# A gated delta rule on unnormalised queries and keys: the norms as factors of a row

### Which function is being tuned?

```python
def l2_normalize(x):
    return x * lax.rsqrt(jnp.sum(x * x, axis=-1, keepdims=True) + EPS)

def gdn_direction(q, k, v, beta, g):            # chunks of 64 tokens
    ...
    decay = jnp.exp(jnp.where(incl, gc[..., :, None] - gc[..., None, :], -jnp.inf))
    kb = kc * bc[..., None]
    lower = jnp.where(strict, jnp.einsum("nbhid,nbhjd->nbhij", kb, kc) * decay, 0.0)
    rhs = jnp.concatenate([vc * bc[..., None], kb * jnp.exp(gc)[..., None]], axis=-1)
    sol = lax.linalg.triangular_solve(lower + eye, rhs, left_side=True, lower=True)
    u, w = sol[..., :GDN_HD], sol[..., GDN_HD:]
    def step(state, inp):
        qi, ki, ui, wi, gi, di = inp
        v_new = ui - jnp.einsum("bhcd,bhde->bhce", wi, state)
        scores = jnp.einsum("bhqd,bhkd->bhqk", qi, ki) * di
        out = (jnp.einsum("bhcd,bhde->bhce", qi * jnp.exp(gi)[..., None], state)
               + jnp.einsum("bhqk,bhke->bhqe", scores, v_new))
        g_last = gi[..., -1:]
        state = (state * jnp.exp(g_last)[..., None]
                 + jnp.einsum("bhcd,bhce->bhde", ki * jnp.exp(g_last - gi)[..., None], v_new))
        return state, out
    ...

def gdn_branch(q, k, v, z, a_f, b_f, a_b, b_b, conv_w, a_log, dt_bias, norm_g):
    qkv = jax.nn.silu(centred_depthwise_conv(jnp.concatenate([q, k, v], axis=-1), conv_w))
    ...
    q = l2_normalize(q.reshape(shp)) * (GDN_HD ** -0.5)
    k = l2_normalize(k.reshape(shp))
    ...
    o = o_f + o_b                               # the tokens forwards and backwards
    o = o * lax.rsqrt(jnp.mean(o * o, axis=-1, keepdims=True) + EPS) * norm_g.astype(F32)
    return o.reshape(bsz, seq, BRANCH_W).astype(z.dtype) * jax.nn.silu(z)
```

### Which lines change?

Queries and keys are no longer normalised. The output of the convolution, with channels on the partitions, is used as it is in place of the turned normalised rows, so that the transposes back (`features`) and their copies go away. One set of norms for queries and keys together is made behind the values' taps. The keys' norms enter the step factors, the values (`VS`, scaled by step factor and norm) and the factor of the old state (`NEGS`); the queries' norms enter the last normalisation of the result. The inverse is no longer scaled by the step factor at its end. The transposes of the cumulated rows move behind a chunk of the next projection. Five of the eight operations on the retention's masks move into the levels of the inverse and the scan, and the masks' Exp to the end of the scan. The weights of the scan are split in halves at other places. The second visit of a chunk's output goes to a buffer of its own, and the two are added after the scan.

```diff
-        cvp = [V(8192), V(9216), V(10240)]
-        squares, qn = V(11264, 2048), V(13312)
+        cvp = [qnT, knT, V(10240)]
+        squares = V(12288, 2048)
...
# TensorE
                 def cumulated():
-                    c.wait("feat_read")
+                    c.wait("sq_ready")
...
-                gemm(D, (512,), ("evac_act",), inside={(0, 2): first_turn, (0, 3): small_turned(16), (1, 3): first_back})
-                gemm(D, (512,), ("evac_act",), inside={(0, 1): second_turn, (1, 0): first_features, (1, 1): cumulated,
-                                                       (1, 3): back_and_rows})
-                prepare(2)
+                gemm(D, (512,), ("evac_act",), inside={(0, 2): first_turn, (1, 0): small_turned(16), (1, 3): first_back})
+                gemm(D, (512,), ("evac_act",), inside={(0, 1): second_turn, (1, 1): cumulated, (1, 3): second_back})
+                prepare(1)
+                cumulated_rows()
+                prepare(1)
                 c.wait("cum_t_read")
                 turn(2)
-                prepare(3)
-                c.wait("qk_ready")
-                features(kn, 2)
-                prepare(3)
-                c.wait("feat_read")
+                prepare(6)
+                c.wait("sq_ready")
+                c.wait("kn_ready")
                 turn_back(2)
...
                 c.wait("inv_scaled")
+                c.wait("vs_ready", 4)
...
# ScalarE
-                features(qnT, 0)
                 convolved(1)
                 square(1)
+                for m in range(M):
+                    last = act.activation(kn[:, 512 * m:512 * m + 512], ps[:, 2 + m, :], ACT.Copy)
+                last.then_inc(sem["kn_ready"], 1)
...
-                features(knT, 2)
...
-                c.wait("mask_arg")
-                act.activation(MASKS, MASKS, ACT.Exp).then_inc(sem["mask_ready"], 1)
                 prepare(4)
                 act.activation(DELTA_Z, DELTA_Z, ACT.Silu).then_inc(sem["delta_z_ready"], 1)
+                c.wait("norms_ready")
                 for level in range(5):
                     prepare(1)
+                    if level < 4:
+                        t, d = ((0, 0), (1, 0), (2, 1), (3, 1))[level]
+                        m, r = scan_chunk(t, d)
+                        for h in range(NH):
+                            v, o = VS[half(r), t, h * P:(h + 1) * P], 8 * m + 4 * d + h
+                            last = act.activation(v, v, ACT.Copy, scale=BETA_NK[half(r), o:o + 1])
+                        last.then_inc(sem["vs_ready"], 1)
                     prepare(1)
...
-                c.wait("o_ready", 4)
+                c.wait("o_sum")
                 act.activation(Lm, o_acc, ACT.Square).then_inc(sem["sq_done"], 1)
+                c.wait("mask_arg")
+                act.activation(MASKS, MASKS, ACT.Exp).then_inc(sem["mask_ready"], 1)
...
# VectorE
-                normalized(0, qn)
+                def norms():
+                    c.wait("sq_ready", 2)
+                    c.step(dve.tensor_reduce(NORMS, squares.rearrange("p (k e) -> p k e", e=HD), AX.X, ALU.add))
+                    prepare(4)
+                    rstd_of(NORMS, 1.0)
+                    c.step(ts(NQ, NQ, HD ** -0.5, None, ALU.mult))
+                    tt(NQ2, NQ, NQ, ALU.mult)
...
+                    c.step(tt(by_direction(BETA_NK), by_direction(BETA), k_norms, ALU.mult))
+                    c.sig(tt(by_direction(BETA_NK2), by_direction(BETA_NK), k_norms, ALU.mult), "norms_ready")
...
                 pump(st.used + 4)
-                normalized(1, kn)
                 gemm(D, (512,), ("evac_act",), ahead=2)
                 later_taps(2)
-                prepare(7)
+                norms()
+                prepare(3)
...
-                    last = dve.tensor_copy(VS[half(r), t, :], ps[half(r), 2 + m, :])
+                    last = tt(heads(VS[half(r), t, :]), heads(ps[half(r), 2 + m, :]), over(BETA_NK[half(r), o:o + 4], P),
+                              ALU.mult)
...
-                retention_masks(l)
+                for h in range(3):
+                    last = retention_mask(h)
+                c.step(last)
...
                 c.sig(last, "low_ready")
-                prepare(4)
...
                 c.step(tt(XT3, XT3, times(MASK["eye"], 16), ALU.add))
+                prepare(4)
                 prepare(4, 0)
                 for i, s in enumerate((2, 4, 8, 16, 32)):
...
                     if s < 32:
                         c.wait("inv_y")
                         c.sig(tt(X3, X3, x_term, ALU.add), "inv_x")
                         c.wait("inv_yt")
                         c.step(tt(XT3, XT3, xt_term, ALU.add))
+                        c.step(both_ways(i - 1) if i else retention_mask(3))
...
-                tt(TB3[:, 0:4, :], XT5[:, 0, 0], over(BETAJ[:, 0:4], CHUNK), ALU.mult)
...
-                for g in range(2):
-                    q = slice(8 + 4 * g, 12 + 4 * g)
-                    last = tt(TB3[:, q, :], X5[:, g, 1], over(BETAJ[:, q], CHUNK), ALU.mult)
-                c.sig(last, "inv_scaled")
-                prepare(1)
-                prepare(1)
+                c.sig(dve.tensor_copy(TB3[:, 4:8, :], ps[:, 1, 0:256].rearrange("p (q f) -> p q f", f=CHUNK)),
+                      "inv_scaled")
...
-                    if t >= 2:
-                        for d in range(2):
-                            m, r = scan_chunk(t, d)
-                            last = tt(OT[half(r), :], OT[half(r), :], O3[half(r), m, :], ALU.add)
-                        c.step(last)
+                    if t:
+                        half_unit(0)
...
             def delta_result():
+                c.sig(tt(o_acc, o_acc, X_, ALU.add), "o_sum")
...
-                head_rstd(Lm, HD, STATS)
+                c.step(dve.tensor_reduce(STATS, Lm.rearrange("p (k e) -> p k e", e=HD), AX.X, ALU.add))
+                c.step(tt(STATS, STATS, NQ2, ALU.mult))
+                rstd_of(STATS, HD)
+                c.step(tt(STATS, STATS, NQ, ALU.mult))
```

More of the change, by code:

```diff
@@ L277, in program @@
             "ot_ready", "out_landed", "out_read", "ov_done", "params_landed", "params_used", "probs_ready",
-            "probs_t", "probs_t_read", "product_sq", "qk_done", "qk_ready", "qs_done", "r_ready", "rec_out",
+            "o_sum", "norms_ready", "kn_ready", "vs_ready", "probs_t", "probs_t_read", "product_sq", "qk_done", "qs_done", "r_ready", "rec_out",
             "rope_done", "row_done", "rs_ready", "rv_ready", "sc_masked", "sc_ready", "small_done",
@@ L382, in program @@
         QS = sm[:, 616:632]
+        NORMS, NQ, NK = sm[:, 680:696], sm[:, 680:688], sm[:, 688:696]
+        NQ2, BETA_NK, BETA_NK2 = sm[:, 696:704], sm[:, 704:720], sm[:, 720:736]
         SAB, SG, SCUM = sm[:, 40:88], sm[:, 88:136], sm[:, 136:184]
@@ L732, in turn_back @@
                     last.then_inc(sem["back_tr"], 1)
[L734 to L741, removed]
                 def first_turn():
@@ L774, in first_back, with second_back @@
                     turn_back(0)
-                def first_features():
-                    c.wait("qk_ready")
-                    features(qn, 0)
-                def back_and_rows():
+                def second_back():
                     c.wait("conv_read")
                     turn_back(1)
-                    cumulated_rows()
                 gemm(D, (512,), ("evac_act",), head=True, first_at=(4,) if l else None)
                 small_gemm(16)
-                gemm(D, (512,), ("evac_act",), inside={(0, 2): first_turn, (0, 3): small_turned(16), (1, 3): first_back})
-                gemm(D, (512,), ("evac_act",), inside={(0, 1): second_turn, (1, 0): first_features, (1, 1): cumulated,
-                                                       (1, 3): back_and_rows})
-                prepare(2)
+                gemm(D, (512,), ("evac_act",), inside={(0, 2): first_turn, (1, 0): small_turned(16), (1, 3): first_back})
[3 more added lines that the diff above has]
+                prepare(1)
                 c.wait("cum_t_read")
@@ L1464, in convolved @@
                     act.activation(cvp[t], cvp[t], ACT.Silu).then_inc(sem["conv_act"], 1)
[L1466 to L1469, removed]
                 gemm(D, (512,), ("evac_act",), read(0))
@@ L2088, in _, with retention_mask, both_ways @@
             G = V(13824)
-            def head_rstd(src, n, dst):
-                c.step(dve.tensor_reduce(dst, src.rearrange("p (k e) -> p k e", e=HD), AX.X, ALU.add))
-                rstd_of(dst, n)
             ret_qk_read = [0]
-            def retention_masks(l):
-                dve.wait_ge(sem["dist_landed"], 16 * (l + 1))
+            def retention_mask(h):
                 RD = DIST.rearrange("p (s n) -> p s n", s=2)
-                for h in range(NH):
-                    last = ts(MASKS[:, 512 * h:512 * h + 512], RD[:, 0, :], LAM[:, h:h + 1], None, ALU.mult)
-                c.step(last)
[L2104 to L2107, removed]
```

(77 more changed lines are left out.)

### Where does the old version spend its time?

One profiled execution on the slowest core, in us unless ns is written; L12 is line 12 of the kernel. 1 busy time (PEld: TensorE's weight loads), 2 busy tenths in 40 slices (PEclk: granted clock), 3 DMA queues, 4 the chain that ended last, 5 costly groups with the idle time before them and its releaser, 6 DMA issues.

```text
span 1719.1 us, 24757 instructions
## 1 busy us (share of the span) xinstructions
PE 1684.0 (98%) x10226; PEld 1386.9 (81%) x10226; DVE 1159.8 (67%) x1833; ACT 951.4 (55%) x1475; POOL 10.1 (1%) x22
## 2 busy tenths in 40 slices
PE   8999999999999999999999999999999999999998
PEld 6777888877778887888888888888888888878886
DVE  6976885679688667555686467655575556885554
ACT  7734644477155446444566767544464456974443
POOL 0000000000000000000000000000000000000000
PEclk9999999999999999999999999999999999999999
DMA  6322445542234555555644325555555555445543
GB/s 246 137 76 99 166 150 199 181 172 99 82 140 149 193 185 185 193 184 183 221 170 160 122 103 189 216 195 185 207 196 184 196 201 203 147 171 184 194 175 146
DMA packets 41872, 291.70 MB, mean 170 GB/s; under 512 B 4672, under 2 KB 4928, under 8 KB 7712
## 3 DMA queue, kind: packets, MB, share of 16 engines
q1 hardware_dynamic: 39312, 280.68, 45.0%
q0 software_dynamic: 2304, 8.91, 1.5%
q10 hardware_dynamic: 144, 0.52, 0.1%
HBM read 289.05 MB, written 1.05 MB: 169 GB/s over the span
## 4 chain that ended last, share of the span: by engine, by line
PE 81%; DVE 12%; ACT 3%; issue 2%; DMA 1%; SPq 0%; DVEq 0%; ACTq 0%
PE pg L476 24%; PE pg L478 24%; PE pg L477 24%; DVE wl L1967 3%; PE ps L845 2%; PE ps L664 2%; DMA raw<-weights 1%; ACT wh L1337 1%; PE ps L888 1%; PE ps L648 0%; PE ps L947 0%; PE ps L1232 0%; DVE hTl L2538 0%; PE ps L1187 0%; PE ps L1117 0%
## 5 line engine op out<-in xcount | busy, mean ns | idle before, releaser
L476 PE MATMUL pg<-wh,hTh 128*128 128x512 f32 x2092 | 833.4, 398 | 2.4 <-DVE hTl L2538 0.9
L478 PE MATMUL pg<-wh,hTl 128*128 128x512 f32 x2092 | 816.8, 390 | 0.0
L477 PE MATMUL pg<-wl,hTh 128*128 128x512 f32 x2092 | 815.8, 390 | 0.0
L1967 DVE TENSOR_TENSOR wl<-raw,wh 128x1024 fp32r<-128x1024 f32 x518 | 609.4, 1220 | 192.6 <-ACT wh L1337 189.7
L1337 ACT ACTIVATE wh<-raw 128x1024 fp32r<-128x1024 f32 x528 | 528.9, 1054 | 203.6 <-DMA raw<-weights 193.2
L476 PEld LDWEIGHTS pg<-wh,hTh 128*128 128x128 f32 x2092 | 393.3, 188 | 86.6 <-issue 8.4
L478 PEld LDWEIGHTS pg<-wh,hTl 128*128 128x128 f32 x2092 | 393.1, 188 | 83.6
L477 PEld LDWEIGHTS pg<-wl,hTh 128*128 128x128 f32 x2092 | 393.7, 188 | 75.3
L1432 ACT ACTIVATE arena<-pg,sm 128x256 f32<-128x256 f32 (+1 forms) x67 | 36.7, 548 | 240.1 <-PE pg L478 240.0
L2625 DVE SCALAR_TENSOR_TENSOR arena<-pg,sm,arena 128x256 f32<-128x256 f32 x88 | 38.5, 480 | 156.2 <-ACT arena L1433 156.2
L1392 ACT ACTIVATE hTh<-ps 128x512 fp32r<-128x512 f32 x60 | 33.7, 599 | 30.9 <-PE ps L664 30.9
(11 more groups left out here) (390 smaller groups left out, 1144.3 us busy)
## 6 DMA issues: line engine op xcount, KB each, us to landing
raw<-weights SPq DMA_DIRECT2D x265, 1024.0 KB, 4.8
arena<-wide POOLq DMA_DIRECT2D x9, 512.0 KB, 3.5
raw<-weights SPq DMA_DIRECT2D x2, 512.0 KB, 6.2
cst<-const_tables POOLq DMA_DIRECT2D x1, 1024.0 KB, 5.3
plainh<-dist_tables POOLq DMA_DIRECT2D x2, 512.0 KB, 5.4
arena<-gate_mix POOLq DMA_DIRECT2D x1, 1024.0 KB, 7.8
x<-x_in ACTq DMA_DIRECT2D x1, 512.0 KB, 3.9
x<-x_in SPq DMA_DIRECT2D x1, 512.0 KB, 9.6
```

What stands on the lines that cost most here:

```text
L476: pe.matmul(dst, lh, rh, start=first, stop=False)
L477: pe.matmul(dst, lh, rl, start=False, stop=False)
L478: return pe.matmul(dst, ll, rh, start=False, stop=last)
L1967: tt(wl[:, slot, h], raw[:, slot, h], wh[:, slot, h], ALU.subtract)\
```

### How fast was the old version?

| What | Value |
|---|---|
| Time, median of 3 runs (lowest to highest) | 1724.28 us (1720.15 to 1724.8) |
| Time of the profiled execution | 1721.02 us |
| Its span in the profile | 1719.1 us |
| TensorE (PE) matmuls busy | 1684.0 us (98%) |
| VectorE (DVE) busy | 1159.8 us (67%) |
| ScalarE (ACT) busy | 951.4 us (55%) |
| Granted TensorE clock, mean | 0.998 |

### Did it help?

New time over old: 1.0052, so slower.

The changed kernel takes 1731.22 us, median of 6 runs (1730.66 to 1733.68), against 1724.18 us (1718.87 to 1724.8) for the kernel before, measured beside it. The ratio is 1.0052, with a 95% interval of 1.0042 to 1.0063: slower by half a per cent, where 1716 us was forecast.

A forecast was written before the change was run, and what follows sets the result against it. TensorE was taken to bound the kernel, busy 1684.0 of 1719.1 us. Gross gain 9.4 us less 1.4 us given back left net 8 us: 1724.3 - 8 = 1716 us, range 1708 to 1723 us eight times in ten.

The forecast's parts named there:

- Two groups of eight transposes: TensorE, each layer: two groups of eight transposes go with no matrix product added, about 4.4 us in all, called certain.
- The wait before the triangular blocks: TensorE's wait before the triangular blocks are turned, 2.1 us in each layer: expected to go entirely, 4.2 us gained.
- The cumulated rows' wait: TensorE's wait for the cumulated rows, 1.5 us in two: should lose half, 0.8 us, as transposes come after more products.
- One exposed mask operation in each layer: Between an inverse's update and its levels' next product: a 0.7 us mask operation, one exposed per layer, 1.4 us given back.
- The strongest way to a slower kernel: Norm chain uncovered ahead of triangular blocks, four mask operations delaying the inverse: 7.7 us per layer lost, giving 1730 us.

### Why was the prediction wrong?

The main cause of the slower kernel is a line that the forecast's sum had no term for. The change moves VectorE's split of one weight unit from right after the triangular blocks to the end of the inverse's start. TensorE then waits 4.3 us in each layer for the low parts, and the twelve matmuls behind the wait start 0.43 instead of 0.23 us apart at half the granted clock. With this split put back alone the kernel took 1718.4 us instead of 1731.2 us; the move alone, made in the kernel before, cost 11.3 us. It is what puts the change on the slower side: all its other parts together are a gain of 0.2% (ratio 0.9978, 0.9969 to 0.9988). That this gain is so small, where 8 us was forecast, has a second cause of nearly the same price: the joint norm chain on VectorE, ahead of the copies of the values. TensorE waits 4.2 us there in each layer, and most of the time that it had gained goes into this wait.

Point by point:

- *Two groups of eight transposes go away in each layer, 4.4 us, and this is certain.* The work went, the time did not follow. TensorE comes to the values' turn back 4.9 us earlier in the first layer. Besides the transposes and the wait for the cumulated rows, this holds something that the forecast overlooked: in the profiled run of the kernel before, a wait of 1.5 us for VectorE's copy of a small projection's result and a stretch at the lower clock behind it (granted 0.83 from 30 to 40 us, 1.00 after the change). But VectorE ends its copies of the values, which TensorE needs next, at 73.09 instead of 73.84 us, so 4.25 of the 4.9 us turn into a wait.
- *The wait before the triangular blocks goes away, 4.2 us, because the joint norm chain ends early enough.* This step failed. That wait did go, but the turning of the blocks starts no earlier (85.91 us, 85.75 before), because a longer wait, 4.2 us in each layer, opened at an earlier place. The forecast followed the chain to the triangular blocks and not to the values' copies, which now take a factor with the keys' norm and so stand behind the reduce (2.29 us) and the small steps (66.90 to 70.39 us). The last taps of the convolution start 6.3 us earlier on VectorE (58.66 us, 65.00 before), now that the 5 us normalisation ahead of them is gone, and the reduce and small steps behind them (5.8 us) take nearly all of it back. The products behind the wait (the cumulated rows, and keys with keys and queries) also ran at half the clock, in the first layer 6.6 us where they took 3.9 us. With the reduce and the root left out the kernel took 1719.6 us, 11.6 us less; that price is of a kernel which computes no norms at all.
- *The cumulated rows' wait loses half.* It went entirely, in both layers.
- *One exposed mask operation in each layer, 1.4 us.* Too much: the waits for the inverse's levels are 0.3 us in each layer. With both long waits taken away the waits for the inverse were 2.5 us in all, so some of this cost may only have been hidden. The inverse and the scan as a whole became shorter: from the inverse's first product to the scan's last, TensorE takes 72.4 us in the first layer where it took 75.8 us.
- *The strongest way to a slower kernel, 1730 us.* The time is close to the measured one and half of the reason holds: the joint norm chain was uncovered. The other half, the mask operations delaying the inverse, is not what happened; the split's wait took its place.
- *No term for the clock.* The sum priced waits by their length alone. Here each new wait of about 4.3 us brought 2.4 to 3.1 us more for the slow work behind it, over a third of its cost.

Taken together the two waits cost 24.3 us: with the split put back and the norms' reduce and root left out the kernel took 1706.9 us, and 1731.2 - 1706.9 = 24.3, the sum of the two savings (12.8 and 11.6 us). What the change removes elsewhere was hidden behind them; how much of it a kernel that still computes its norms could keep was not tested.

### What carries over to other kernels?

When an engine runs its program in order, look at every line that a diff moves on it, filler work above all: ask who consumes it, when that consumer arrives, and whether the old place was a hole in which the work was free. Here the split left a hole of 2.7 us and went behind work that TensorE needed only later. When a factor is folded into a later operand, follow its chain to the first consumer, not to the one that waited longest before. Work that goes away on one engine is a gain only as far as the engine it meets next is ready earlier too. And price a new wait of TensorE with the work behind it, since the clock may fall.

### What did the runs show of the hardware?

A wait of 2.12 us before the triangular blocks in the kernel before left the granted clock at 1.00; waits of 4.25 and 4.31 us in the kernel after were followed by stretches at 0.50. The Trainium skill, "TensorE: Matmul & The Clock Gate", section "HAM oscillation — how this bites in real kernels", describes the same pattern: a wait between groups of products, the lower clock at the start of the next group, and a cost at every repetition. These runs agree, at both places and in both layers.

The length of a wait alone does not decide. In the kernel before, a wait of only 1.49 us early in the first layer was followed by matmuls that start 0.43 us apart, with a granted clock of 0.50 from 34 to 36 us:

```profile
32.59 0.62 PE L696 MATMUL ps<-sm 128*128 128x16 f32 x4 [1.49 <-DVE sm L2070]
...
33.53 0.63 PE L477 MATMUL pg<-wl,hTh 128*128 128x512 f32 x1
33.95 0.63 PE L478 MATMUL pg<-wh,hTl 128*128 128x512 f32 x1
```

In the same kernel with the split late, a wait of 1.59 us at the same place left them 0.23 us apart.

Nor is a wait the only thing that the clock follows. In the kernel before with the split late, the products of keys with keys and queries of the first layer took 3.42 us where they took 2.08 us in the kernel before, and no wait stood ahead of them; the window shows the clock at 0.66:

```profile
75.00:80.00 5.00, 5.00 (x72) 4.62 (x72) 4.92 (x10) 2.58 (x4) 0.00 (x0) 0.66 0.00 0
```

What TensorE did just before were the 32 small products of the cumulated rows (8x128, 1.96 us). The second layer of the same kernel kept 1.00 in its stretch from 405 to 410 us. The two kernels without the norms' reduce and root show the same in the other layer: the second layer's products took 3.62 and 3.01 us behind a wait of 0.20 us, the first layer's 2.08 us. Why one layer fell and the other did not stays open.

In the kernel before TensorE also stood 1.8 us and about 1.3 us inside the inverse without any wait that the profile shows ("issue", 3.2 us in two layers); in the kernel after no such time is among the longest waits. With the split alone moved late in the kernel before, it stayed (2.9 us), though the inverse started 5.6 us later there; so a shift in time alone did not take it away. What it was, and which other part of the change did, was not tested.
